# Filter stage of a diffusion block: setup loads folded in, sums moved off GpSimd, new order of work

### Which function is being tuned?

```python
def hyena_filter(L, w1, b1, w2, b2, w3, b3, sin_freq, decay):
    ...
    z = jnp.concatenate([t[:, None], jnp.cos(ang), -jnp.sin(ang)], axis=-1)
    h = jnp.sin(sin_freq[0] * (z @ w1 + b1))
    h = jnp.sin(sin_freq[1] * (h @ w2 + b2))
    h = (h @ w3 + b3).reshape(L, 2, D_HYENA)
    h = (h * jnp.exp(-t[:, None, None] * jnp.abs(decay)[None])).astype(jnp.float32)
    k_circ = jnp.concatenate([h[:, 0], jnp.zeros((1, D_HYENA), jnp.float32), h[:0:-1, 1]], axis=0)
    return k_circ / jnp.sum(jnp.abs(k_circ), axis=0, keepdims=True)
```

### What was edited?

The setup block goes. Its three loads, and those of `hid` and `cond`, are issued by ScalarE at the start of the filter stage, each kind with a semaphore of its own. `z` comes in two halves, and TensorE waits only for `w1` and the half that it needs. In the reduction two of seven VectorE instructions go to ScalarE: `take` computes frequency times (sum plus bias) out of PSUM, `unshift` takes the rounding constant off; VectorE's order over halves and layers is written out by hand. Tokens of group 0 and two of the next stage's weights are loaded before the second four pieces of `w_mod`; three local windows, the other weights and the tokens of group 1 follow the second layer; the other local windows come last.

In the loop VectorE adds the magnitudes itself, on two accumulators by the parity of n (`add(n - 3)` after the product of n); the select of t-1 comes after the first product of t, the scaling of t at the end of t. Token squares start four n earlier and are summed by eight TensorE matmuls into a PSUM row, copied out by ScalarE and turned by four small transposes. The norm takes eight matmuls in place of four. GpSimd keeps its memsets.

```diff
-def setup_phase(nc, core):
-    d = core.d
...
-            @block.sync
-            def _(sp):
-                sp.dma_start(core.vec[:, :], d["vec"]).then_inc(const_in, 16)
-                sp.dma_start(core.corec[:, :], d["corec"]).then_inc(const_in, 16)
-                sp.dma_start(core.mean[:, :], d["mean"]).then_inc(const_in, 16)
-                sp.wait_ge(const_in, 48)
-        clear(nc, sems)
...
+        SQUARE_AT = {2 * k + 6: k for k in range(KD)}
+        SUM_AT = {2 * k + 10: k for k in range(KD)}
-        MEAN_AT, FLIP_AT, LOCAL_AT = 28, 14, 14
-        mean_square = ps_m[:, ds(2 * MOD1, PER)]
+        ROW_AT, MEAN_AT, FLIP_AT, LOCAL_AT = 28, 30, 14, 14
...
         @block.sync
         def _(sp):
-            sp.dma_start(z[:, :], d["z"]).then_inc(z_in, 16)
-            sp.wait_ge(zeroed, 2)
+            for c in range(2):
+                sp.dma_start(z[:, ds(quarter * c, quarter)], d["z"][:, ds(quarter * c, quarter)]).then_inc(z_in[c], 16)
+                if c == 0:
+                    sp.wait_ge(zeroed, 1)
+                    for h in range(2):
+                        sp.dma_start(w1[FEATS * h:FEATS * h + FEATS, ds(64 * h, 64)], d["filt_w1"]).then_inc(w1_in, 16)
             for h in range(2):
-                sp.dma_start(w1[FEATS * h:FEATS * h + FEATS, ds(64 * h, 64)], d["filt_w1"]).then_inc(z_in, 16)
-                sp.dma_start(w2[64 * h:64 * h + 64, ds(64 * h, 64)], d["filt_w2"]).then_inc(z_in, 16)
-                sp.dma_start(hid[64 * h:64 * h + 64, :], d["filt_hid"]).then_inc(z_in, 16)
-            sp.dma_start(cond[:, :, :], d["cond"]).then_inc(z_in, 16)
+                sp.dma_start(w2[64 * h:64 * h + 64, ds(64 * h, 64)], d["filt_w2"]).then_inc(w2_in, 16)
...
             for n in range(WM):
                 load_mod(n)
-            sp.wait_ge(zeroed, 2)
+            sp.wait_ge(w3_zeroed, 1)
...
+            load_tokens(0, x_in)
+            load_weights(range(2))
             for n in range(WM, 2 * GROUPS):
                 load_mod(n)
-            load_tokens(0)
-            for k in range(KD):
-                load_local(k)
-
-            for h in range(2):
-                sp.wait_ge(x_in[h], 16)
-            load_tokens(1)
             sp.wait_ge(layer, 4)
             for c in range(2):
                 sp.wait_ge(moved[c], 16)
-            for c in range(FIRST):
-                sp.dma_start(core.first_weights(c), d["w_in"][U0 + c]).then_inc(next_x, 16)
+            for k in range(XL):
+                load_local(k)
+            load_weights(range(2, FIRST))
+            load_tokens(1, [next_x, next_x])
+            for k in range(XL, KD):
+                load_local(k)
             for h in range(2):
-                sp.wait_ge(x_in[h], 32)
-            sp.wait_ge(next_x, 16 * FIRST)
+                sp.wait_ge(x_in[h], 16)
+            sp.wait_ge(next_w, 16 * FIRST)
+            sp.wait_ge(next_x, 32)
...
-            pool.memset(ksum[:, :], 0.0).then_inc(ksum_done, 1)
-
-
-            for n in range(2 * N_T):
-                pool.wait_ge(kabs_done, n + 1)
-                pool.wait_ge(ksum_done, n + 1)
-                nc.gpsimd.tensor_tensor(ksum[:, :], ksum[:, :], kabs[:, n % KABS, :], ALU.add).then_inc(ksum_done, 1)
-                k = SUMS.get(n - 1, 0)
-                if k:
-                    pool.wait_ge(x_sq, k)
-                    pool.wait_ge(x_used, k)
-                    nc.gpsimd.tensor_tensor(xsum[:, :], xsum[:, :], sq[:, k % SQ, :], ALU.add).then_inc(x_used, 1)
+            pool.memset(ksum[:, :, :], 0.0).then_inc(ksum_set, 1)
...
-            pe.wait_ge(z_in, 16 * N_Z)
-            filter_layer(0, 0)
-            filter_layer(0, 1)
+            pe.wait_ge(w1_in, 32)
+            for c in range(2):
+                pe.wait_ge(z_in[c], 16)
+                filter_layer(0, c)
             pe.wait_ge(silu, 1)
+            modulation(0)
+            pe.wait_ge(w2_in, 32)
             for c in range(2):
-                modulation(c)
                 pe.wait_ge(layer, c + 1)
                 filter_layer(1, c)
+            modulation(1)
+
+            def sum_squares(k):
+                pe.wait_ge(x_sq, k + 1)
+                if k == 0:
+
+                    pe.wait_ge(mod_out, 3)
+                nc.tensor.matmul(ps_s[0:32, 0, :], core.mean[:, 0:32], sq[:, k % SQ, :], start=(k == 0), stop=(k == KD - 1)).then_inc(x_used, 1)
...
+                if n in SUM_AT:
+                    sum_squares(SUM_AT[n])
                 if n == MEAN_AT:
                     pe.wait_ge(mod_done, 1)
-                    pe.wait_ge(x_used, KD)
+                    pe.wait_ge(row_out, 1)
                     for m in range(PER):
-                        last = nc.tensor.matmul(mean_square[:, m:m + 1], xsum[:, ds(P * m, P)], core.mean[:, 0:1], start=True, stop=True)
+                        last = nc.tensor.transpose(mean_square[:, m, :], ms_row[:, ds(P * m, P)], core.ident[0:32, 0:32])
-            pe.wait_ge(ksum_done, 2 * N_T + 1)
+            pe.wait_ge(ksum_done, 2 * N_T)
             pe.wait_ge(eps_added, 2)
             for q in range(KH):
-                last = nc.tensor.matmul(ps_n[:, q:q + 1], ksum[:, ds(P * q, P)], ones[:, :], start=True, stop=True)
+                for side in range(2):
+                    last = nc.tensor.matmul(ps_n[:, q:q + 1], ksum[:, side, ds(P * q, P)], ones[:, :], start=(side == 0), stop=(side == 1))
             last.then_inc(norm_mm, 1)
...
+            for h in range(2):
+                act.dma_start(hid[64 * h:64 * h + 64, :], d["filt_hid"]).then_inc(hid_in, 16)
+            act.dma_start(cond[:, :, :], d["cond"]).then_inc(cond_in, 16)
+            for tile, name in ((core.vec, "vec"), (core.corec, "corec"), (core.mean, "mean")):
+                act.dma_start(tile[:, :], d[name]).then_inc(set_in, 16)
+            act.wait_ge(cond_in, 16)
             nc.scalar.activation(core.cond[:, :, :], cond[:, :, :], ACT.Silu).then_inc(silu, 1)
+            def take(n, c):
+                at = ds(quarter * c, quarter)
+                act.wait_ge(mm_layer, 2 * n + c + 1)
+                nc.scalar.activation(h2[:, at], ps_h[:, at], ACT.Identity, bias=shift[:, n:n + 1], scale=hid[:, 2 * n + 1:2 * n + 2]).then_inc(argument, 1)
+
+            def unshift(n, c):
+                at = ds(quarter * c, quarter)
+                act.wait_ge(rounded, 2 * n + c + 1)
+                nc.scalar.activation(turns[:, at], turns[:, at], ACT.Identity, bias=shift[:, 2:3]).then_inc(whole, 1)
+
             def sine(n, c):
-                act.wait_ge(wrap, CHAIN * (2 * n + c + 1))
+                act.wait_ge(clamped, 2 * n + c + 1)
...
-            sine(0, 0)
+            act.wait_ge(hid_in, 32)
+            act.wait_ge(shifted, 3)
+            for c in range(2):
+                take(0, c)
+            for c in range(2):
+                unshift(0, c)
+            for c in range(2):
+                sine(0, c)
             modulation(0)
-            sine(0, 1)
-            modulation(1)
+            for c in range(2):
+                take(1, c)
+                unshift(1, c)
             act.wait_ge(const_in, 16 * N_CONST)
             nc.scalar.activation(decay[:, :, :], decay[:, :, :], ACT.Abs).then_inc(ready, 1)
             sine(1, 0)
             sine(1, 1)
+            modulation(1)
...
-                if n in SUMS:
-                    square(SUMS[n])
+                if n in SQUARE_AT:
+                    square(SQUARE_AT[n])
+                if n == ROW_AT:
+                    act.wait_ge(x_used, KD)
+                    nc.scalar.activation(ms_row[:, :], ps_s[0:32, 0, :], ACT.Copy).then_inc(row_out, 1)
...
+            dve.memset(w3[FILTER_HIDDEN:, :], 0.0).then_inc(w3_zeroed, 1)
+            dve.memset(shift[:, 2:3], -magic).then_inc(shifted, 1)
+            dve.wait_ge(hid_in, 32)
+            for n in range(2):
+                tt(shift[:, n:n + 1], hid[:, 2 * n:2 * n + 1], hid[:, 2 * n + 1:2 * n + 2], ALU.mult).then_inc(shifted, 1)
+            dve.wait_ge(set_in, 48)
...
-            for n in range(2):
-                for c in range(2):
-                    at = ds(quarter * c, quarter)
-                    chain(nc.vector.tensor_scalar(y, ps_h[:, at], hid[:, 2 * n:2 * n + 1], hid[:, 2 * n + 1:2 * n + 2], ALU.add, ALU.mult))
-                    chain(nc.vector.tensor_scalar(w, y, float(1 / (2 * np.pi)), magic, ALU.mult, ALU.add))
-                    chain(nc.vector.tensor_scalar(w, w, -magic, None, ALU.add))
-                    chain(nc.vector.scalar_tensor_tensor(y, w, -two_pi_1, y, ALU.mult, ALU.add))
-                    chain(nc.vector.scalar_tensor_tensor(y, w, -two_pi_2, y, ALU.mult, ALU.add))
-                    chain(nc.vector.scalar_tensor_tensor(y, w, -two_pi_3, y, ALU.mult, ALU.add))
-                    chain(nc.vector.tensor_scalar(w, y, pi_below, -pi_below, ALU.min, ALU.max))
+            def turn_count(n, c):
+                at = ds(quarter * c, quarter)
+                dve.wait_ge(argument, 2 * n + c + 1)
+                if n:
```

(60 more changed lines are left out.)

73 lines of the change are left out of this document (39 added, 34 removed).

### What did one profiled run look like?

The page is one execution under the profiler, slowest core; times in us unless marked ns, Lnnn a source line. Parts: engine busy times, 40 slices in busy tenths (PEclk is TensorE's granted clock), DMA queues, the critical chain, the costliest instruction groups (busy, mean ns, idle before and its releaser), DMA issues. The chain is left out here.

```text
span 1052.2 us, 13071 instructions; the slowest of 8 cores (1037.2 to 1052.2 us)
## 1 busy us (share of the span) xinstructions
PE 900.1 (86%) x4950; PEld 721.2 (69%) x4950; DVE 705.5 (67%) x1001; ACT 401.9 (38%) x667; POOL 441.3 (42%) x235
## 2 busy tenths in 40 slices
PE   5697479999994989989599798699798499999995
PEld 1122248878883556657499797368778399999995
DVE  5769686878856779998495976657561558767103
ACT  0469452432310322220251311535423366666432
POOL 0059673213000047777122500313143359888782
PEclk9899779999997989999799899689998799999998
DMA  6946820300002432222665875212263145556651
GB/s 170 289 160 174 282 81 1 80 1 1 1 1 62 155 120 91 90 62 78 193 199 146 234 232 177 69 46 80 81 230 103 59 138 183 181 181 183 178 181 40
DMA packets 54663, 131.86 MB, mean 125 GB/s; under 512 B 6269, under 2 KB 12037, under 8 KB 54535
## 3 DMA queue, kind: packets, MB, share of 16 engines
q1 hardware_dynamic: 49591, 119.22, 37.5%
q10 hardware_dynamic: 5010, 11.81, 3.6%
HBM read 122.48 MB, written 5.77 MB: 122 GB/s over the span
## 5 line engine op out<-in xcount | busy, mean ns | idle before, releaser
L1208 POOL TENSOR_TENSOR ring_w_lo<-ring_w_raw,ring_w_hi 128x1024 fp32r<-128x1024 f32 x74 | 179.5, 2436 | 82.4 <-ACT ring_w_hi L1203 82.0
L134 PE MATMUL hyin_acc<-hyin_act_hi,hyin_w_hi 128*128 128x512 f32 x256 | 103.3, 403 | 7.7 <-DVE hyin_act_lo L758 6.7
L134 PE MATMUL up_acc<-ffn_hi,ring_w_hi 128*128 128x258 f32 x352 | 101.1, 287 | 6.5 <-DVE ffn_lo L2254 5.3
L1203 ACT ACTIVATE ring_w_hi<-ring_w_raw 128x1024 fp32r<-128x1024 f32 x74 | 78.0, 1057 | 74.4 <-DMA ring_w_raw<-in_w_up 36.7
L136 PE MATMUL hyin_acc<-hyin_act_hi,hyin_w_lo 128*128 128x512 f32 x256 | 100.8, 394 | 0.0
L135 PE MATMUL hyin_acc<-hyin_act_lo,hyin_w_hi 128*128 128x512 f32 x256 | 100.6, 393 | 0.0
L136 PE MATMUL up_acc<-ffn_hi,ring_w_lo 128*128 128x258 f32 x352 | 100.2, 285 | 0.0
L135 PE MATMUL up_acc<-ffn_lo,ring_w_hi 128*128 128x258 f32 x352 | 100.2, 285 | 0.0
L979 PE MATMUL hy_own<-hy_x_own,hy_w_own 128*128 128x260 f32 x320 | 75.7, 392 | 5.3 <-DMA hy_w_own<-in_w_in 5.3
L979 PEld LDWEIGHTS hy_own<-hy_x_own,hy_w_own 128*128 128x128 f32 x320 | 62.2, 195 | 22.8 <-DMA hy_w_own<-in_w_in 7.0
L134 PEld LDWEIGHTS up_acc<-ffn_hi,ring_w_hi 128*128 128x128 f32 x352 | 67.6, 192 | 7.6 <-issue 6.0
(11 more groups left out here) (389 smaller groups left out, 2453.7 us busy)
## 6 DMA issues: line engine op xcount, KB each, us to landing
ring_w_raw<-in_w_up SPq DMA_DIRECT2D x44, 512.0 KB, 3.6
loc_wm_and_sum<-in_w_mod SPq DMA_DIRECT2D x64, 256.0 KB, 4.2
ring_w_raw<-in_w_down SPq DMA_DIRECT2D x22, 512.0 KB, 3.9
hy_w_own<-in_w_in SPq DMA_DIRECT2D x20, 512.0 KB, 3.7
filt_wm<-in_w_mod SPq DMA_DIRECT2D x8, 1024.0 KB, 15.9
hy_kc<-scratch_kc SPq DMA_DIRECT2D x9, 512.0 KB, 6.8
att_bias<-in_rpb SPq DMA_DIRECT2D x16, 288.0 KB, 2.9
...
```

The lines of the kernel that those rows point to most:

```text
L134: nc.tensor.matmul(out, w_hi, x_hi, start=first, stop=False)
L1203: self.nc.scalar.activation(self.hi[:, slot, :, :], self.raw[:, slot, :, :] if there is None else there, ACT.Copy).then_inc(self.hi_done, 1)
L1208: self.nc.gpsimd.tensor_tensor(self.lo[:, slot, :, :], self.raw[:, slot, :, :] if there is None else there, self.hi[:, slot, :, :].bitcast ...
```

### How fast was the old version?

| | us |
|---|---|
| three timed runs, median (lowest to highest) | 1055.93 (1055.37 to 1058.48) |
| the profiled execution, its own time | 1054.01 |
| its span, slowest core (core 0) | 1052.2 |
| spans of the eight cores | 1037.2 to 1052.2 |

### Faster or slower?

Change in run time: -0.75%.

The changed kernel takes 1049.88 us (median of eight runs) against 1056.82 us for the kernel before on the same chip: a ratio of 0.9925, with a 95% interval of 0.9901 to 0.9949, so 5 to 10 us less. The ratio leaves out one of the eight runs (1071.51 us), in which some cores were granted a lower clock. Forecast were 9.1 us less. The profiled execution took 1049.32 us, its span on the slowest core, core 0, is 1047.5 us. On that core the next stage's first instruction stands at 122.51 us instead of 130.92; as the median of the eight cores it moved from 130.8 to 121.7 us, by 9.1. The stages behind it took 925.0 us instead of 921.3 on core 0 (1047.5 - 122.5, 1052.2 - 130.9); they were not touched, and in one execution the spans of the cores lie between 1026.5 and 1047.5 us, so I read the change by the end of its own stage.

What follows compares the result with a forecast made beforehand. It took VectorE to end the loop's turns after one dependent line at the start. Start 41.1, first turns to 57.8, loop 51.2 and tail 12.8 gave stage end 121.8, 9.1 us saved: 1044.9 us, 1046.8 on the median; range 1040 to 1054.

Steps and rivals of the forecast that it cites:

- The sum: Whole stage: its end at 109.0 + 12.8 = 121.8 us against 130.92, 9.1 us saved.
- three marks: Signs of error: store landing in the loop under 5 or over 10 us, VectorE awaiting ScalarE each turn, reduction after 16.
- Start: From the first loads to the Exp table load: 41.1 us against 49.38, 8.3 us saved.
- The bound for the constants: Before VectorE clears the sines: constants on ScalarE's queue, issued by 4.5, land at 8 us at the latest.
- First turns: Table load to product t=2 stays 12.2 us, t=2 takes 4.5, so t=3 begins at 57.8, 9.3 sooner.
- Loop: From t=3 to t=15: 51.2 us, with six turns of 4.78 behind loads and quiet ones of 3.7 or 3.97.
- the end of the loads: DMA queues during the loop: some 23.5 MB at 246 and 304 GB/s end near 90 us, in turn t=9.
- Tail: From t=15 to the next stage: 12.8 us where 8.86 stood, with 3.7 for the norm's matmuls.
- A: Loop: stores never hold VectorE, all turns are quiet, 45.8 us in place of 51.2; kernel 1041.4 us; chance 0.16.
- B: Loop: load backlog lasts throughout, twelve turns of 4.78 take 57.4 us; 2.9 us saved, kernel 1053.0; chance 0.14.
- C: Before t=2: first stores get through only at 90 rather than 53; stage ends at 153, kernel 1078 us; chance 0.06.
- D: Loop: long scalings are not GpSimd's doing, turns take 4.87 us, twelve 58.4; 1.9 saved, kernel 1054.0; chance 0.04.

Runs made afterwards that it cites:

- e4: Changed kernel with the sines' rows cleared by GpSimd instead of VectorE: stage end 120.3 us, ratio 0.9916 to the kernel before.
- e9: Kernel before with only the token squares moved to TensorE, magnitudes staying on GpSimd: stage end 130.2 us, ratio 1.0004 to the kernel before.
- e3: Changed kernel with the magnitudes' sums back on GpSimd: stage end 122.4 us, ratio 0.9935 to the kernel before.
- e10: Changed kernel with SyncE's loads in the order of the kernel before: stage end 127.7 us, ratio 0.9998 to the kernel before.
- e2: Changed kernel with GpSimd adding an unread tile to itself once per magnitude tile: stage end 135.9 us, ratio 1.0083 to the kernel before.
- e1: Kernel before with only the setup block removed and its loads issued by ScalarE: stage end 126.3 us, ratio 0.995 to the kernel before.

### Why was the prediction right, and where it was not?

**The sum.** Forecast were 121.8 us for the end of the stage, measured 122.51 on core 0. But two of the three marks that I had named for being wrong came true: the first reduction's multiply-adds start after 16 us, at 17.15, and stores land in under 5 us from t=6 on (2.9 and less), one earlier store in over 10. Against the sum the table load came 1.6 us late, the way to t=2 took 2.0 more and the turn of t=2 3.0 more, the loop 5.4 less and the tail 0.5 less. That these errors of either sign cancel to 0.7 is luck.

*Start.* The step for TensorE (4.3) measured 4.99. The bound for the constants, landed at 8 at the latest, failed: `mean`, issued at 3.60, took 6.2 us. The first multiply-add came at 17.15 instead of 14.9, the table load at 42.72 instead of 41.1. ScalarE's two operations took 1.20 and 1.15 us each, 1.2 as taken. e4 shows the rest of that step: with the memset off VectorE, 1.4 us come back.

*First turns.* I had kept the 12.2 us from the table load to t=2. They became 14.2. The second product of t=0 waits for TensorE (3.43 us at 49.05), which itself waited for the first copy of the sines, landed 9.8 us after its issue, a transfer that the sum does not have. Product t=3 came at 64.41 instead of 57.8; it waits for a store of t=1, and the sum has such a wait at t=2 only.

*Loop.* 45.8 us instead of 51.2. A quiet turn is 3.46, not 3.7 or 3.97: starts on VectorE lie 0.60 apart where I added durations less a little. And two scalings wait, 3.5 us in all, where I had put six turns of about 1 us more. The term that failed is the end of the loads: they were through at 80, not 90, since they went at about 300 GB/s from 10 to 80 us and not at the 246 of the earlier trace rows, and since five local windows of 544 KB that I had counted in went out only from 84 us on. With little left in SyncE's queue a store takes 2.0 us (median of eight, 90 to 122 us).

*Tail.* 12.3 us instead of 12.8, the norm's matmuls 3.54 at a granted clock of 0.50, 1.2 GHz, as taken.

**The argument.** Here two steps of the prediction fail, though the number does not show it. "The line that ends it is VectorE" was half of it: GpSimd, with three additions per turn, was as full (13.57 of 14 us, beside VectorE's 13.79; the earlier trace rows had two of them back to back, and I read them only as neighbours), and e9 shows the turns shorten when only one of its additions goes, while e3 shows that taking the others away too gains 0.7 us. And the sum goes from the loop through the norm to the barrier as if nothing else could end last; that what is saved in the loop is saved at the stage's end holds only because the change moves the loads. I had the burst of the earlier trace rows as a cost to stores, 5.3 us of waits, and never asked when its last byte lands: 1.8 us before SyncE's last wait ends, as its rows show.

Without the new load order (e10) the rest of the change is worth 3.1 us in the stage and nothing that its ratio can show; with it 9.1. I had booked that order as a burden on the loop's first half. It is one, and it is also what lets the gain through.

**The rivals.** A (stores unhindered) is out: a store of t=1 took 11.0 us, and 1041.4 is 8 us below the measured time. That its 45.8 us for the loop are the measured ones is chance: they are made of shorter turns and 3.5 us of waits. The Trainium skill's rule of "DMA: Bandwidth & Descriptors", section "Queues, rings and completion order", that speaks for A is not borne out by that store; the later ones landed fast, but with little in the other queue. B is out: on none of the cores does VectorE wait for a store behind 84 us. C is out: the stores of t=0 had landed at 56.9 us, with the other queue full until 80. D is out: with GpSimd empty no scaling is above 0.49 us, and e2 brings 1.26 back with nothing else changed. The Trainium skill, "SBUF — State Buffer", section "Who interferes with whom", says that VectorE and GpSimd take a shared pair of ports in turn, for a whole instruction, and that an instruction of VectorE with at most one input in SBUF, outside its two-port modes, stays out of it. By that rule the products are spared; the trace agrees, with 0.68 in e2.

**Where the 9.1 us come from.** The start alone gives 4.5 (e1). The rest, 4.6, needs shorter turns and the early loads together: e9 has the first without the second and gets 0.6, e10 has everything but the second and gets 3.1, less than the start alone. With the squares off GpSimd the magnitudes' move adds 0.7 us (e3), no more than the scatter; what it would be worth with the squares left on GpSimd was not tried.
